# Taking the up projection's weights in fp32, as stationary blocks with the tokens moving

### What does this kernel compute?

```python
x = x + rmsnorm(mix @ w_out, norm_post_mix)          # (512, 1024)
h2 = rmsnorm(x, norm_pre_ffn)
up = causal_dwconv(h2 @ w_up, conv_f_w, conv_f_b)     # w_up (1024, 5632), 3 taps over time
u_gate, u_val = split(up, 2)
y = gelu(u_gate) * u_val                              # (512, 2816)
x = x + rmsnorm(y @ w_down, norm_post_ffn)            # w_down (2816, 1024)
```

### Which lines change?

The up tiles are not split. TensorE reads each raw fp32 tile as sixteen stationary blocks of 128 x 128, and the 66 token columns of `g_f` (h2 in fp32, no longer split) move. Their product has channels on partitions, so the four transposes a group go. VectorE takes it out of PSUM with the norm's factor, which a small matmul with a matrix of ones has spread over the partitions, and then applies the taps from SBUF. The `w_down` tiles are still split, all of them after the up stage in the order of VectorE and ScalarE.

```diff
+WHOLE = range(TILE["up0a"], TILE[f"up{N_UPG - 1}b"] + 1)
...
-PART_SLOT = slots(PARTS, [TILE["za0b"]])
+PART_SLOT = slots(PARTS, [TILE["za0b"]], WHOLE)
...
# SyncE: when a raw buffer is free
-                    sp.wait_ge(lo_ready, m + 1)
+                    if m in WHOLE:
+                        sp.wait_ge(tile_done, m + 1)
+                    else:
+                        sp.wait_ge(lo_ready, n_split(m + 1))
...
# ScalarE
             for g in range(N_UPG):
-                n = TILE[f"up{g}a"]
+                first_tap(g)
                 if g:
-                    split_hi(n + 4)
...
-                A(u_tm[g % 2][0:M, :], bank[4 + g % 2][0:M, :], ACT.Copy, scale=rs_c[0:M, 2:3]).then_inc(up_read, 1)
...
+                    gelu(g - 1)
+            split_hi(TILE["down0"])
             gelu(N_UPG - 1)
+            for g in range(1, N_UPG):
+                split_hi(TILE[f"down{g}"])
...
# VectorE
-            split_lo(TILE["up0a"])
...
+            def up_out(g):
+                dve.wait_ge(tile_done, TILE[f"up{g}b"] + 1)
...
+                V.tensor_tensor(u_s[g % 2][:, :, :], bank[4 + g % 2][:, 0:KT * M].rearrange("p (a b) -> p a b", b=M),
+                                rs_bc[:, :].unsqueeze(1).to_broadcast([P, KT, M]), ALU.mult).then_inc(up_read, 1)
...
             for g in range(N_UPG):
-                n = TILE[f"up{g}a"]
-                split_lo(n + 4)
...
+                up_out(g)
+                taps(g)
+                if g:
+                    gated_parts(g - 1)
+            split_lo(TILE["down0"])
             gated_parts(N_UPG - 1)
+            for g in range(1, N_UPG):
+                split_lo(TILE[f"down{g}"])
...
# TensorE
+            def whole_tile(psum, n, x, k0, first, last):
+                pe.wait_ge(w_landed[RAW_SLOT[n]], 16 * RAW_SLOT[:n + 1].count(RAW_SLOT[n]))
+                for k in range(KT):
+                    for v in range(KT):
+                        c = HALF * k + P * v
+                        ins = MM(psum[:, M * v:M * v + M], w_raw[RAW_SLOT[n]][:, c:c + P], x[:, k0 + k, :],
+                                 start=first and k == 0 and v == 0,
+                                 stop=last and k == KT - 1 and v == KT - 1)
+                return ins.then_inc(tile_done, 1)
...
-                    half_tile(psum, TILE[f"up{g}" + "ab"[b]], block_of(g_hi), block_of(g_lo), KT * b, b == 0, b == 1)
-                if g:
-                    up_turn(g - 1)
+                    whole_tile(bank[4 + g % 2], TILE[f"up{g}" + "ab"[b]], g_f, KT * b, b == 0, b == 1)
```

More of the change, by code:

```diff
@@ L72, with n_split, slots @@
 GELU_S = 0.7978845608028654
-def slots(few, new_at):
+WHOLE = range(TILE["up0a"], TILE[f"up{N_UPG - 1}b"] + 1)
+def n_split(n):
+    return n - sum(m < n for m in WHOLE)
+def slots(few, new_at, without=()):
     turn, of = list(range(few)), []
     for n in range(N_TILES):
+        if n in without:
+            of.append(None)
+            continue
         turn.append(len(turn) if n in new_at else turn.pop(0))
@@ L161, in layer @@
         ffn, ffn_end = over(off_h)
-        g_hi = ffn("g_hi", [P, KD, M], F32R)
-        g_lo = ffn("g_lo", [P, KD, M], F32R)
+        g_f = ffn("g_f", [P, KD, M])
         yf = ffn("yf", [P, KF, 2 * OWN], F32R)
-        u_tm = [ffn(f"u_tm{s}", [P, HALF]) for s in range(2)]
+        u_s = [ffn(f"u_s{s}", [P, 4, M]) for s in range(2)]
+        ones = ffn("ones", [P, P])
+        rs_diag = ffn("rs_diag", [P, M])
+        rs_bc = ffn("rs_bc", [P, M])
         u_c = [ffn(f"u_c{s}", [P, 4, OWN]) for s in range(2)]
@@ L362, in layer @@
         h2_turned = sem("h2_turned")
-        h2_hi_ready = sem("h2_hi_ready")
+        ones_made = sem("ones_made")
+        rs_spread = sem("rs_spread")
+        rs_diag_made = sem("rs_diag_made")
+        rs_bc_ready = sem("rs_bc_ready")
         h2_ready = sem("h2_ready")
         up_read = sem("up_read")
-        up_turned = sem("up_turned")
         gate_tap2 = sem("gate_tap2")
@@ L536, in _ @@
             i_times_x(HEADS - 1)
+            pool.wait_ge(tile_done, TILE[f"P{HEADS - 1}"] + 1)
+            G.memset(ones[:, :], 1.0).then_inc(ones_made, 1)
             def gated(g):
@@ L822, in rms_halves @@
                 A(r, r, ACT.Exp, scale=-0.5).then_inc(rs, 1)
-            split_hi(TILE["up0a"])
             rms_halves(M, lambda b: bank[b][0:M, :], lambda b: (tile_done, TILE[f"out{b}b"] + 1), 0,
                        out_squared, out_half, out_ln, out_rs)
-            split_hi(TILE["up0b"])
             for b in range(2):
                 act.wait_ge(h2_turned, b + 1)
-                blocks4(bank[2 + b][:, 0:KT * M], g_hi, b).then_inc(h2_hi_ready, 1)
-            for n in range(TILE["up1a"], TILE["up2b"]):
-                split_hi(n)
+                A(g_f[:, KT * b:KT * b + KT, :].rearrange("p a b -> p (a b)"), bank[2 + b][:, 0:KT * M], ACT.Copy)\
+                    .then_inc(h2_ready, 1)
             rms_halves(M, lambda b: x1[0:M, HALF * b:HALF * b + HALF], lambda b: (x1_ready, b + 1), 2,
                        x1_squared, x1_half, x1_ln, x1_rs)
+            act.wait_ge(rs_spread, 1)
+            A(rs_bc[:, :], bank[2][:, 0:M], ACT.Copy).then_inc(rs_bc_ready, 1)
             def gelu(g):
@@ L843, in first_tap @@
             def first_tap(g):
-                act.wait_ge(up_turned, g + 1)
+                act.wait_ge(up_read, g + 1)
                 if g >= 2:
@@ L849, in first_tap @@
                     c = O_FFN + FPB * (4 * g + v)
-                    A(u_c[g % 2][:, v, :], bank[6 + g % 2][:, M * v + HALO:M * v + M], ACT.Identity,
+                    A(u_c[g % 2][:, v, :], u_s[g % 2][:, v, HALO:M], ACT.Identity,
                       bias=col(pv, c + FFN_TAPS), scale=col(pv, c + FFN_TAPS - 1)).then_inc(gate_tap2, 1)
-            act.wait_ge(x1_rs, 1)
+            nc.scalar.preload_act_table(ACT.Gelu_apprx_tanh)
             for g in range(N_UPG):
-                n = TILE[f"up{g}a"]
+                first_tap(g)
                 if g:
-                    split_hi(n + 4)
[L859 to L866, removed]
-                A(u_tm[g % 2][0:M, :], bank[4 + g % 2][0:M, :], ACT.Copy, scale=rs_c[0:M, 2:3]).then_inc(up_read, 1)
-                if g:
[L869 to L881, removed]
+                    gelu(g - 1)
+            split_hi(TILE["down0"])
             gelu(N_UPG - 1)
-            split_hi(TILE["down10"])
+            for g in range(1, N_UPG):
+                split_hi(TILE[f"down{g}"])
             for b in range(2):
@@ L897, in split_lo @@
             def split_lo(n):
-                dve.wait_ge(hi_ready, n + 1)
+                dve.wait_ge(hi_ready, n_split(n + 1))
                 V.tensor_tensor(w_lo[PART_SLOT[n]][:, :], w_raw[RAW_SLOT[n]][:, :],
@@ L1233, in _ @@
                                        in1=h2_tm[0:M, cols], op0=ALU.mult, op1=ALU.add).then_inc(h2_scaled, 1)
[L1234 to L1238, removed]
             gained(M, 0, out_squared, g_post, out_gained)
@@ L1242, in _ @@
                 add_to(x1, M, b, out_gained, out_rs, x1_ready)
+            dve.wait_ge(x1_rs, 1)
+            V.tensor_scalar(rs_diag[0:M, :], ident[0:M, 0:M], rs_c[0:M, 2:3], None, ALU.mult).then_inc(rs_diag_made, 1)
+            def up_out(g):
+                dve.wait_ge(tile_done, TILE[f"up{g}b"] + 1)
+                if g == 0:
+                    dve.wait_ge(rs_bc_ready, 1)
+                if g >= 2:
+                    dve.wait_ge(tap0, 4 * g - 4)
+                    dve.wait_ge(gate_tap2, 2 * g - 2)
+                V.tensor_tensor(u_s[g % 2][:, :, :], bank[4 + g % 2][:, 0:KT * M].rearrange("p (a b) -> p a b", b=M),
+                                rs_bc[:, :].unsqueeze(1).to_broadcast([P, KT, M]), ALU.mult).then_inc(up_read, 1)
             def taps(g):
-                dve.wait_ge(gate_tap2, 2 * g + 2)
-                uc = u_c[g % 2]
+                uc, us = u_c[g % 2], u_s[g % 2]
+                dve.wait_ge(up_read, g + 1)
                 for v in (2, 3):
                     c = O_FFN + FPB * (4 * g + v)
-                    V.tensor_scalar(uc[:, v, :], bank[6 + g % 2][:, M * v + HALO:M * v + M], col(pv, c + FFN_TAPS - 1),
+                    V.tensor_scalar(uc[:, v, :], us[:, v, HALO:M], col(pv, c + FFN_TAPS - 1),
                                     col(pv, c + FFN_TAPS), ALU.mult, ALU.add).then_inc(value_tap2, 1)
                 for t, after in ((1, tap1), (0, tap0)):
-                    for v in range(4):
-                        src = bank[6 + g % 2][:, M * v:M * v + M]
+                    for v in (2, 3, 0, 1):
                         if t == 0:
-                            dve.wait_ge(tap1, 4 * g + v + 1)
+                            dve.wait_ge(tap1, 4 * g + (2, 3, 0, 1).index(v) + 1)
                         elif v >= 2:
                             dve.wait_ge(value_tap2, 2 * g + v - 1)
-                        V.scalar_tensor_tensor(out=uc[:, v, :], in0=src[:, t:t + OWN],
+                        else:
+                            dve.wait_ge(gate_tap2, 2 * g + v + 1)
```

(26 more changed lines are left out.)

### What did one profiled run look like?

One profiled execution on the slowest core, in us unless ns is written; L12 is line 12 of the kernel. 1 busy time (PEld: TensorE's weight loads), 2 busy tenths in 40 slices (PEclk: granted clock), 3 DMA queues, 4 the chain that ended last, 5 costly groups with the idle time before them and its releaser, 6 DMA issues.

```text
span 411.5 us, 4833 instructions; the slowest of 8 cores (402.6 to 411.5 us)
## 1 busy us (share of the span) xinstructions
PE 370.9 (90%) x1708; PEld 258.8 (63%) x1708; DVE 333.1 (81%) x465; ACT 267.8 (65%) x334; POOL 74.7 (18%) x89
## 2 busy tenths in 40 slices
PE   6895999999999999999999899779899998877674
PEld 5683777767778888677686676335556655444341
DVE  1668378669896607888988889989999999999992
ACT  2546352668776228958778587546589997763933
POOL 1006003050505001305023031100000232322240
PEclk9998799999999999999999999969989999999989
DMA  7999065432544303376294688795999999989101
GB/s 179 319 267 342 3 222 202 158 150 102 205 148 160 102 13 140 116 258 205 103 336 151 232 279 277 236 305 178 317 343 349 345 345 366 309 311 289 67 2 25
DMA packets 13362, 87.00 MB, mean 211 GB/s; under 512 B 1474, under 2 KB 2130, under 8 KB 3354
## 3 DMA queue, kind: packets, MB, share of 16 engines
q1 hardware_dynamic: 12708, 86.16, 62.5%
q10 hardware_dynamic: 630, 0.53, 0.4%
HBM read 85.89 MB, written 0.26 MB: 209 GB/s over the span
## 4 chain that ended last, share of the span: by engine, by line
PE 42%; DVE 42%; DMA 5%; issue 4%; ACT 4%; SPq 2%; DVEq 0%; ACTq 0%
DVE w_lo L899 23%; PE bank L1336 7%; PE bank L1337 7%; PE bank L1341 7%; DMA w_raw<-weights_dram 5%; PE bank L1409 5%; PE bank L1413 5%; PE bank L1410 5%; DVE u_c L1259 4%; ACT w_hi L564 2%; PE bank L1462 2%; DVE xc L1027 1%; DVE u_c L1250 1%; DVE sp_t L937 1%; DVE yf L1270 1%
## 5 line engine op out<-in xcount | busy, mean ns | idle before, releaser
L899 DVE TENSOR_TENSOR w_lo<-w_raw,w_hi 128x2048 fp32r<-128x2048 f32 x77 | 174.0, 2282 | 25.4 <-ACT w_hi L564 25.4
L564 ACT ACTIVATE w_hi<-w_raw 128x2048 fp32r<-128x2048 f32 x74 | 139.4, 1907 | 18.5 <-PE bank L1341 12.6
L1336 PE MATMUL bank<-w_hi,h_hi 128*66 128x512 f32 (+1 forms) x144 | 58.9, 409 | 6.0 <-DVE h_lo L969 5.7
L1337 PE MATMUL bank<-w_hi,h_lo 128*66 128x512 f32 (+1 forms) x144 | 57.6, 400 | 0.0
L1409 PE MATMUL bank<-h_hi,w_hi 128*128 128x512 f32 x128 | 51.4, 401 | 0.0
L1410 PE MATMUL bank<-h_lo,w_hi 128*128 128x512 f32 x128 | 50.4, 394 | 0.0
L545 POOL TENSOR_TENSOR u_y<-u_c 128x128 f32<-128x128 f32 x11 | 23.5, 2137 | 116.4 <-ACT u_c L838 116.4
L1341 PE MATMUL bank<-w_lo,h_hi 128*66 128x512 f32 (+1 forms) x144 | 37.9, 394 | 1.2 <-DVE w_lo L899 1.1
L522 POOL TENSOR_TENSOR k_t<-k_t,f_t 128x445 f32<-128x445 f32 x8 | 8.2, 1022 | 162.6 <-DVE f_t L1007 162.6
L1336 PE MATMUL bank<-w_hi,g_hi 128*66 128x512 f32 x88 | 35.7, 406 | 0.3 <-issue 0.3
L1337 PE MATMUL bank<-w_hi,g_lo 128*66 128x512 f32 x88 | 35.3, 401 | 0.0
(11 more groups left out here) (192 smaller groups left out, 590.7 us busy)
## 6 DMA issues: line engine op xcount, KB each, us to landing
w_raw<-weights_dram SPq DMA_DIRECT2D x77, 1024.0 KB, 7.2
x_in<-x_dram SPq DMA_DIRECT2D x4, 512.0 KB, 12.9
lru_w<-lru_w_dram SPq DMA_DIRECT2D x1, 1024.0 KB, 18.1
g_pre<-gains_dram SPq DMA_DIRECT2D x1, 512.0 KB, 6.9
v_own<-v_tm ACTq DMA_DIRECT2D x2, 132.0 KB
x<-x_dram SPq DMA_DIRECT2D x1, 264.0 KB
g_post<-gains_dram SPq DMA_DIRECT2D x1, 264.0 KB
g_pref<-gains_dram SPq DMA_DIRECT2D x1, 264.0 KB
```

The lines of the kernel that those rows point to most:

```text
L564: A(w_hi[PART_SLOT[n]][:, :], w_raw[RAW_SLOT[n]][:, :], ACT.Copy).then_inc(hi_ready, 1)
L899: V.tensor_tensor(w_lo[PART_SLOT[n]][:, :], w_raw[RAW_SLOT[n]][:, :], w_hi[PART_SLOT[n]][:, :].bitcast(F32), ALU.subtract).then_inc(lo_rea ...
L1336: MM(psum, xh, part_of(w_hi, n, k), start=first, stop=False)
L1337: return MM(psum, xl, part_of(w_hi, n, k), start=False, stop=False)
```

### What were the times without the change?

| what | value |
|---|---|
| time, median of 3 runs | 414.73 us (413.18 to 416.15) |
| the profiled execution | 413.28 us, span of the slowest core 411.5 us |
| TensorE busy | 370.9 us (90%) |
| VectorE busy | 333.1 us (81%) |
| ScalarE busy | 267.8 us (65%) |
| `w_lo` splits on VectorE | 77 of 2.28 us |
| `w_hi` splits on ScalarE | 74 of 1.91 us |
| chain that ended last, from 270 us on | VectorE `w_lo` 48.5%, taps (L1250, L1259) 15.8% |
| 298 to 310 us | granted clock 0.86, DMA 336 GB/s |
| 310 to 350 us | granted clock 1.00, DMA 351 and 355 GB/s |
| 350 to 370 us | granted clock 1.00, DMA 308 GB/s |

### Faster or slower?

New time over old: 1.0079, so slower.

Over all its executions the changed kernel took 1.0079 times the time of the kernel before (95% interval 1.0053 to 1.0105): 3.3 us more on 414.73 us, 418.0 us. In five of its ten executions (441.59 to 484.58 us) cores ran at a clearly lower granted clock (the share of TensorE's full 2.4 GHz that it was given), in four of them a single core that took 480 to 483 us at a mean of 0.83, while none of 27 executions of the kernel before took over 441.0 us; the five lift the median to 430.26 us and are left out of this ratio and of all that follows.

A forecast was written before the change was run, and what follows sets the result against it. It took TensorE's weight loads to bound the up stage, ending near 375 us; 3.5 us, then 25 us of splits, put the last split at 403.5 to 404, with 10.5 us behind: span some 2.5 us longer, 417 us, range 409 to 425.

The forecast's parts named there:

- Cost of a pair: Up stage on TensorE: a load costs by its columns, so a load and multiply pair stays near 0.11 us.
- Length of the stage: Up stage on TensorE: 704 pairs of load and multiply take 75 to 80 us, or 7 us a group.
- the transfers would keep up: Up stage: the weights, at 3.0 us a tile by 351 GB/s, come faster than TensorE uses them.
- Start and end of the stage: Up stage: it starts near 297 us, where it began near 298.1 us before, and ends near 375 us.
- The gain ahead of it: Before the up stage: without the split of h2 and the split ahead of it, the start moves from 298.1 to near 297 us.
- the sum: Whole span: last split at 403.5 to 404 us instead of 401.0, so the span grows by some 2.5 us.
- Behind the stage: After the up stage: 3.5 us of eviction, taps and ScalarE's split, 25 us of splits, then 10.5 us to the end.
- VectorE's relief in the up stage is not used for the down tiles: Up stage: VectorE's freed time goes unused; eleven w_lo splits at 2.24 us all come behind the stage.
- a pitch set by the moving side: Up stage, faster case: some 0.06 us a pair, weights bound the stage, last split near 381 us, time 395 us.
- a lower clock: Up stage, slower case: a pitch of 0.12 us or more, 84 us of up stage, and 423 us.

### Why was the prediction right, and where it was off?

**The outcome.** I forecast no clear change, 417 us; the ratio puts it at 418.0 us, +0.8% (interval 0.5 to 1.05%). It lies so near the border between "within 1%" (given 0.42) and "slower by over 1%" (given 0.38) that the run does not choose firmly between them. The main cause is that the change swaps one limit of the up stage for another of almost the same size. VectorE had taken 7.05 us a group of the up projection for two splits, taps and a small split; TensorE now takes 7.15 us for 64 pairs of a load of 128 columns and a multiply. The number that shows it is the pitch, the distance between the starts of two loads: 0.112 us a pair whether 34, 66 or 128 token columns move (29 loads in 3.32 us each time, at the full clock), and 0.062 us once the loaded blocks have 64 columns, with which the kernel took 398.7 us.

**Cost of a pair: right.** I took it from the warming matmuls at the kernel's start, 32 loads of 128 columns in 3.65 us, and from two loads of 64 columns that start 0.06 us apart, and expected that the load costs by its columns, so that 66 moving columns in place of 128 would not shorten the pair. The second of these rows was thin, a single distance behind a pause of 0.81 us; it took the run with half-width blocks to bear it out. The new pairs measured 0.112 us. In the Trainium skill, "TensorE: Matmul & The Clock Gate", section "LDWEIGHTS (loading the stationary operand)", a load takes its columns divided by 1.2 in nanoseconds, 107 for 128 and 53 for 64. The pitches here agree within 10 ns (112 and 62; whether the load alone sets the 62 no run shows), but only at the full clock: at the lower level the pair of 128 columns took 213 ns.

**Length of the stage: right, at its upper side.** I gave 75 to 80 us; it was 78.9. That the transfers would keep up was right too: TensorE never waited for them in the stage, which ran at 298 GB/s.

**Start and end of the stage: off.** I had the stage start near 297 us and end near 375 us; on the profiled core it ran from 298.8 to 377.7. The gain ahead of it was there, 1.3 us on each core between the last product of the out projection and the first of the up projection, where I had counted 1.1. But the profiled core had ended its out projection 1.9 us later than the core of the profile before, and such a difference between cores is no part of the change. What is part of it is the length: the sum counted 78 us for the stage, 0.9 too few. With that, with the 0.2 us more gained ahead and 0.1 less behind, its 2.5 us more become 3.1, and the ratio says 3.3.

**Behind the stage: the times right, one premise wrong.** I forecast 3.5 us of eviction, taps and ScalarE's first split, 25 us of splits and 10.5 us of tail; measured were 3.3 us (377.7 to 380.99), 25.2 us (to 406.2) and 10.4 us. What I had wrong is that all eleven down splits lie behind the stage only now. In the kernel before, too, the first of them began at 368.1 us, when the up product was about to end (368.7 us), and the taps of three groups came behind it. That is why the product took 70.6 us before and takes 78.9 us now at nearly the same pace, and why 3.9 us of it come back behind. That VectorE's relief in the up stage is not used for the down tiles is the second half of the cause, and it was shown: with four of the eleven down splits moved into the up stage the kernel took 0.990 of the time before, 7.3 us less than the changed kernel, and TensorE's stage kept its 78.7 us. With all eleven behind the up stage, what VectorE no longer does there is waiting, 38.6 us of it.

**The two other ways that I named.** For a pitch set by the moving side, I had 395 us. The kernel with half-width blocks came to that pitch (0.062 us) and took 398.7: the mechanism, transfers at 3.0 us a tile, was the right one, and what I missed is that the last down tiles are then waited for as well, so that the splits do not run back to back: the last one ended at 386.8 us and not near 381. For a lower clock I had 423 us, from 0.12 us a pair. That was sized far too low: when the clock fell, with 34 columns moving, a pair took 0.213 us and the kernel 486.1 us.

### What carries over to other kernels?

For fp32 products with a short moving side, count the loads: each fp32 matmul was two loads of the stationary block here, and with blocks of 128 columns the load alone set the pace, 0.112 us, for 34, 66 and 128 moving columns. Fewer tokens gain nothing (with 34 in place of 66 the pitch stayed, and then the clock fell). When a change frees an engine in one stage only, ask what that engine still has to do in the next stage and move it forward in the same change; here that was worth 7.3 us, more than the change itself moved. And look at the granted clock of such a stage on every core, since it can fall inside it: with 34 columns moving that made 486.1 us of 418.

### What did the runs show of the hardware that was not expected?

The load's pitch follows TensorE's granted clock. With the same blocks a pair took 0.112 us at a granted clock of 1.00 (2.4 GHz) and 0.213 us at 0.50 (1.2 GHz), 1.9 times as much.

The pitch of 0.112 us does not hold for every block of 128 columns. The transposes of h2 in the kernel before load blocks of 66 x 128, and four of these loads take 0.33 us; without the 0.14 us of the last one that is 0.063 us a load:

```profile
296.67 0.33 PEld L1419 LDWEIGHTS bank<-ident,h_tm 66*128 66x128 f32 x4 [1.19 <-DVE h_tm L1232]
```

These differ from the new pairs in being transposes and in having 66 rows, and no run shows which of the two makes them cheaper.

The clock fell under a TensorE that was busy without a gap. With 34 columns moving (one execution), TensorE of the profiled core had been busy through every microsecond since the stage began at 299 us, at a granted clock of 1.00; between 303 and 304 us it fell, and it stayed at 0.50 to the end of the stage at 445.5 us, 142 us later. The other seven cores were at 0.50 from 303 us on as well. With 128 columns moving it did not fall at that point on any core. The kernel with 64-column blocks kept 1.00 from 303 to 345 us, on every core, although TensorE waited about 1 us for most of the late tiles. The Trainium skill, "TensorE: Matmul & The Clock Gate", section "What's actually happening", has the clock gate set by how busy the engine has been recently, between 1.2 and 2.4 GHz. The two levels agree with the rows; the busy share in the profile alone does not tell which of them holds.
